# A hybrid attention and convolution layer: projection order, TensorE's order of work, and buffers of the first half changed

**Trace summary.** One profiled execution on the slowest core, in us unless ns is written; L12 is line 12 of the kernel. 1 busy time (PEld: TensorE's weight loads), 2 busy tenths in 40 slices (PEclk: granted clock), 3 DMA queues, 4 the chain that ended last, 5 costly groups with the idle time before them and its releaser, 6 DMA issues.

```text
span 960.1 us, 14730 instructions; the slowest of 8 cores (954.2 to 960.1 us)
## 1 busy us (share of the span) xinstructions
PE 863.3 (90%) x4448; PEld 400.2 (42%) x4448; DVE 545.3 (57%) x737; ACT 462.4 (48%) x674; POOL 182.4 (19%) x218
## 2 busy tenths in 40 slices
PE   0579779788988997999899999999999999999998
PEld 0334334343443443444344444444444444444443
DVE  4577545753563434234357888884266877778322
ACT  2253556586767776788624454543113444334000
POOL 3001032114104530000003233230002232331000
PEclk9999979999999999999999999999999999999999
DMA  8997463273202202955549878661785334331232
GB/s 169 184 199 173 80 118 78 47 142 55 37 21 60 74 33 60 226 141 156 170 109 209 149 120 132 109 115 44 201 214 133 68 72 81 66 67 23 88 131 88
DMA packets 54651, 106.63 MB, mean 111 GB/s; under 512 B 28592, under 2 KB 29872, under 8 KB 54192
## 3 DMA queue, kind: packets, MB, share of 16 engines
q0 software_dynamic: 13968, 47.73, 29.9%
q1 hardware_dynamic: 40608, 57.96, 21.1%
HBM read 129.29 MB, written 16.78 MB: 152 GB/s over the span
## 4 chain that ended last, share of the span: by engine, by line
PE 70%; DVE 8%; issue 8%; DMA 6%; ACT 5%; POOL 1%; ACTq 0%; DVEq 0%; SPq 0%; POOLq 0%
PE ps L698 23%; PE ps L577 19%; PE ps L715 16%; PE ps L664 5%; PE ps L681 4%; DMA arena<-w_ada 4%; DVE arena L1064 3%; DMA arena<-x 2%; DVE arena L1067 2%; ACT arena L808 2%; ACT arena L742 1%; DVE arena L962 1%; PE ps L668 1%; ACT arena L820 1%; DVE arena L911 0%
## 5 line engine op out<-in xcount | busy, mean ns | idle before, releaser
L698 PE MATMUL ps<-arena 128*128 128x512 bf16 x1408 | 307.3, 380 | 5.2 <-DVE arena L911 2.8
L577 PE MATMUL ps<-arena 128*128 128x512 bf16 x1016 | 260.4, 390 | 23.7 <-DVE arena L962 16.3
L698 PEld LDWEIGHTS ps<-arena 128*128 128x128 bf16 x1408 | 137.8, 98 | 173.2 <-issue 9.7
L808 ACT ACTIVATE arena<-ps 128x1024 bf16<-128x1024 f32 (+2 forms) x160 | 140.0, 894 | 51.0 <-PE ps L668 26.9
L577 PEld LDWEIGHTS ps<-arena 128*128 128x128 bf16 x1016 | 96.7, 100 | 141.9 <-issue 45.5
L715 PE MATMUL ps<-arena 128*128 128x512 bf16 x704 | 152.3, 379 | 0.8 <-DVE arena L1067 0.8
L1064 DVE SCALAR_TENSOR_TENSOR arena<-ps,arena 128x1023 f32<-128x1023 f32 x88 | 112.5, 1279 | 65.0 <-POOL arena L1178 32.5
L1067 DVE SCALAR_TENSOR_TENSOR arena<-ps,arena 128x1022 f32<-128x1022 f32 x88 | 112.7, 1281 | 9.5 <-DVE arena L1064 0.5
L837 ACT ACTIVATE arena<-ps,arena 128x1024 f32<-128x1024 f32 x88 | 96.1, 1107 | 39.7 <-PE ps L698 39.6
L715 PEld LDWEIGHTS ps<-arena 128*128 128x128 bf16 x704 | 68.8, 98 | 84.2 <-issue 1.3
L664 PE MATMUL ps<-arena 128*128 128x512 bf16 (+1 forms) x320 | 90.5, 354 | 8.7 <-ACT arena L808 8.4
(11 more groups left out here) (93 smaller groups left out, 650.6 us busy)
## 6 DMA issues: line engine op xcount, KB each, us to landing
arena<-w_up POOLq DMA_DIRECT2D x44, 512.0 KB, 6.6
arena<-x SPq DMA_DIRECT2D x32, 512.0 KB, 5.3
arena<-w_ada POOLq DMA_DIRECT2D x24, 512.0 KB, 7.8
arena<-x1d SPq DMA_DIRECT2D x24, 512.0 KB, 5.4
x1d<-arena SPq DMA_DIRECT2D x16, 512.0 KB, 2.9
out<-arena SPq DMA_DIRECT2D x16, 512.0 KB, 3.2
arena<-w_down POOLq DMA_DIRECT2D x22, 256.0 KB, 7.9
arena<-w_out SPq DMA_DIRECT2D x8, 512.0 KB, 3.7
```

Source lines behind the costliest of these rows:

```text
L577: ins = pe.matmul(bank(BANK[u]), lhs, rhs, start=kc == 0, stop=kc == 7)
L698: ins = pe.matmul(P[:, t2 * 512:(t2 + 1) * 512], UPAN[idx % 3][:, kc, gv * 128:(gv + 1) * 128], H2T[:, kc, hf * 1024 + t2 * 512:hf * 1024 ...
L808: act.activation(out=PT[i % 3][:, 0:width], in_=bank(BANK["s", i], 2)[:, 0:width], func=AF.Exp).then_inc(s["a_p"], 1)
```

**Old kernel.**

| | before |
|---|---|
| time, median of 3 runs | 963.23 us (962.13 to 963.81) |
| profiled execution's own span, slowest core | 960.1 us |
| spans of the eight cores | 954.2 to 960.1 us |
| TensorE busy | 863.3 us (90%) |
| VectorE busy | 545.3 us (57%) |
| ScalarE busy | 462.4 us (48%) |
| GpSimd busy | 182.4 us (19%) |
| chain that ended last | PE 70%, DVE 8%, issue 8%, DMA 6%, ACT 5% |

**Reference program.**

```python
mod = (c_act @ w_ada + b_ada)[:, None, :]
sh1, sc1, g1, sh2, sc2, g2 = jnp.split(mod, N_MOD, axis=-1)
h = rmsnorm(x, norm1_g) * (1 + sc1) + sh1
proj = h @ w_in
q, k, v, fg, xin, bg, cg = jnp.split(proj, IN_SPLITS, axis=-1)
q = rmsnorm(q.reshape(b, s, ATTN_HEADS, HEAD_DIM), q_norm_g)      # k likewise
logf = jax.nn.log_sigmoid((fg + b_forget).astype(jnp.float32))
attn = forgetting_attention(q, k, v, logf).reshape(b, s, ATTN_WIDTH)   # causal
conv = bg * causal_dwconv(cg * xin, conv_mix_w)
x = x + g1 * (jnp.concatenate([attn, conv], axis=-1) @ w_out)
h2 = rmsnorm(x, norm2_g) * (1 + sc2) + sh2
u_gate, u_val = jnp.split(causal_dwconv(h2 @ w_up, ffn_conv_w), 2, axis=-1)
return x + g2 * ((jax.nn.silu(u_gate) * u_val) @ w_down)
```

**Change tried.** The projections of a chunk are reordered: values, forget logits, keys, then queries, and the conv inputs last. Attention of chunk n now stands beside the conv inputs of its own chunk and the keys, queries and values of the next; attention of the last chunk stands beside that chunk's conv inputs and the output projection. The merge by proportion is replaced by a model of all five engines, run when the program is built: it has estimated durations, dependencies, PSUM banks and slots, and at each step TensorE takes from the list of projections or the list of heads the unit that can begin first; if both can begin within 0.12 us, a target share of attention decides. The same model orders the units of the other engines. In the engine programs: four slots for query and key copies instead of two, a buffer of its own for the copy of "cb" (it shared one with that of "cx") and for the squares of the norm (they shared one with the softmax denominators), the load of the query weights put ahead of the conv weights, and waits that follow the last reader of the hidden chunk, which is now "cb". The arena grows by 8,192 bytes per partition, and the scratch of GpSimd-issued DMAs is set to 8,192 bytes. The feed-forward list keeps its order on TensorE.

```diff
--- before.py
+++ after.py
@@ -15,7 +15,7 @@
 D_FF = 2816
 NJ = 22
 EPS = 1e-6
-ARENA_BYTES = 212736
+ARENA_BYTES = 220928
 
 SEMS = [
 
+def attention_units():
+
+    out = [("s", 0), ("s", 1)]
+    for i in range(len(ITEMS)):
+        if i + 2 < len(ITEMS):
+            out.append(("s", i + 2))
         out.append(("p", i))
     return out
...
+def keyed_units(tc):
+
+    main = [group(("v", 4 * tc + t4)) for t4 in range(4)] + [group(("fg", tc))] if tc else []
     main += [group(("qk", tc, 4))]
     main += [group(("qk", tc, n)) + [("fin", tc, n - 1)] for n in (5, 6, 7)]
+    main += [group(("qk", tc, 0)) + [("fin", tc, 7)]]
+    main += [group(("qk", tc, n)) + [("fin", tc, n - 1)] for n in (1, 2, 3)]
+    return main
+
+
+def conv_units(tc):
+
+    main = []
     for j in range(4):
-        main.append(group(("cx", tc, j)) + ([("fin", tc, 7)] if j == 0 else []) + group(("cc", tc, j)) + group(("cb", tc, j)))
-    main += [group(("qk", tc, 0))]
-    main += [group(("qk", tc, n)) + [("fin", tc, n - 1)] for n in (1, 2, 3)]
-    if tc:
-        main[0] = main[0] + [("fin", tc - 1, 3)]
-    out = []
-    for n, us in enumerate(main):
-        out += us + extra.get(n, [])
-    return out
-
-
...
+def streams():
+
+    heads = list(attention_units())
+    proj = []
+
+    def lane(main, extra):
+        out = []
+        for n, us in enumerate(main):
+            out += us + extra.get(n, [])
+        return out
+
+    proj += lane(keyed_units(0), {0: [("na", 4)], 1: [("nb", 4), ("na", 5)], 4: [("nb", 5), ("na", 6)]})
+    for tc in range(3):
+        extra = {}
+
+        def at(n, *us):
+            extra.setdefault(n, []).extend(us)
+
+        if tc == 0:
+            at(2, ("nb", 6), ("na", 7))
+            at(6, ("nb", 7))
         else:
+            at(7, ("ev", 4 * tc + 7))
+        if tc < 2:
+            for k, n in enumerate((13, 16, 19, 22)):
+                at(n, ("na", 4 * (tc + 2) + k))
+            for k, n in enumerate((11, 13, 15, 17, 19, 21, 23, 24) if tc == 0 else (1, 3, 5, 8, 10, 12, 15, 18)):
+                at(n, ("mod", 8 * tc + k))
+        else:
+            at(1, ("g1", 0))
+            at(2, ("g1", 1))
+            for k, n in enumerate((12, 13, 15, 16, 18, 19, 21, 23)):
+                at(n, ("fold", k))
+        proj += lane(conv_units(tc) + keyed_units(tc + 1), extra)
+    outs = lane(conv_units(3), {0: [("x5", 1)], 11: [("x5", 0)]})
 
     def out_tile(t):
         return group(("oa", t)) + group(("o", t))
 
-    outs += group(("oa", 0)) + [("fin", 3, 3)] + group(("o", 0)) + [("x5", 1)] + out_tile(1)
+    outs += out_tile(0) + out_tile(1)
...
-    order += [("x5", 0)] + merge(outs, attention_units(3), 1.0)
+    proj += outs
...
+def cost(u):
+
+    k = u[0]
+    if k in ("s", "p"):
+        return sum(0.004 + n * 0.00042 for _, _, n, _ in ITEMS[u[1]][3]) + (0.11 if k == "s" and ITEMS[u[1]][2] == "m" else 0.0)
+    if k == "ex":
+        return 0.10 + 0.000833 * ITEMS[u[1]][4]
+    if k == "ev":
+        return 2.1 if u[1] < 8 else 3.5
+    return {"h": 0.86, "v": 0.86, "fg": 0.86, "qk": 0.86, "cx": 0.86, "cc": 0.86, "cb": 0.86, "oa": 0.86, "o": 0.86, "fin": 0.22,
...
+    def follows(self, u):
+        k, a = u[0], u[1:]
...
+        if k == "s":
+            tc, h = ITEMS[a[0]][0], ITEMS[a[0]][1]
+            out = [(("qm", tc, h // 2), P), (("f3", tc), 3.2)] + [((("km" if tc else "kd"), tc, n), P) for n in (4, 5, 6, 7)]
+            return out + ([(("ex", a[0] - 2), P)] if a[0] >= 2 else [])
...
+    def begin(self, u, lowest):
+
+        t = self.ready(u)
+        if t is None:
+            return None
+        if u[0] in ("h", "fin", "nb", "mod", "g1", "g2"):
+            b = self.bank(u)
+            if b is None:
+                return None
+            t = max(t, b[0])
+        return max(t, lowest)
+
...
+        proj, heads, ffn = list(self.proj), list(self.heads), list(self.ffn)
+        pe = lambda u: ENGINE.get(u[0]) == "PE"
+        share = self.share(proj, heads)
+        spent = 0.0
+        given = 0.0
+        while proj or heads or ffn:
+            while proj and not pe(proj[0]):
+                self.note(proj.pop(0))
+            if not proj and not heads:
+                while ffn and not pe(ffn[0]):
+                    self.note(ffn.pop(0))
+                if not ffn:
+                    break
+            lanes = [x for x in (proj, heads) if x] or [ffn]
+            for _ in range(400):
+                self.others(self.free["PE"] + 0.01)
+                options = []
+                for lane in lanes:
+                    t = self.begin(lane[0], self.free["PE"])
+                    if t is not None:
+                        options.append((t, lane))
+                if options:
+                    break
+                self.others(self.next_time())
+            assert options, ([lane[0] for lane in lanes], self.free)
+            if len(options) == 2:
+                first = min(o[0] for o in options)
+                near = [o for o in options if o[0] <= first + 0.12]
+                if len(near) == 2:
+                    lane = heads if share(spent) >= given else proj
+                    t = [o for o in options if o[1] is lane][0][0]
+                else:
+                    t, lane = min(options, key=lambda o: o[0])
+            else:
+                t, lane = options[0]
+                if len(lanes) == 2 and t > self.free["PE"] + 0.05:
+
+                    self.others(t)
+                    other = lanes[0] if lane is lanes[1] else lanes[1]
+                    t2 = self.begin(other[0], self.free["PE"])
+                    if t2 is not None and t2 < t:
+                        t, lane = t2, other
+            u = lane.pop(0)
+            if lane is proj:
+                spent += cost(u)
...
+    def share(self, proj, heads):
+
...
+            stage[at] += cost(u)
+        work = [sum(cost(u) for u in heads if ITEMS[u[1]][0] == tc) for tc in range(4)]
+        x = stage[0]
+        marks.append((x, 0.0))
+        for tc in range(4):
+            x += stage[tc + 1]
+            y += work[tc]
+            marks.append((x - LEAD[tc], y))
+
+        def due(spent):
+            for (x0, y0), (x1, y1) in zip(marks, marks[1:]):
+                if spent <= x1:
+                    return y0 + (y1 - y0) * max(0.0, spent - x0) / (x1 - x0)
+            return marks[-1][1] + 1.0
+        return due
+
+
+LEAD = (2.0, 2.0, 2.0, 0.0)
+
+
...
+def build_sequence():
+
+    model = Model()
+    out = prologue() + model.run()
+    return [("gt",) + u[1:] if u[0] == "gp" else u for u in out]
 
 
@@ -412,7 +836,7 @@
 
 
 def build_nc():
-    nc = bass.Bass("TRN2", target_bir_lowering=False)
+    nc = bass.Bass("TRN2", target_bir_lowering=False, dynamic_dma_scratch_size=8192)
     Dm = {}
 
     def din(name, shape, dt=F32):
@@ -449,6 +873,7 @@
 
 
         O_WIN, O_HT, O_KPAD, O_VP, O_QPAD, O_MIX = 0, 51328, 67712, 100480, 125056, 133248
+        O_MORE = 212736
         O_PT, O_X, O_XN, O_QC, O_RS, O_SQ, O_XS, O_Z, O_AV, O_FE, O_FF, O_HI, O_FT, O_RD, O_SMALL = (
             166016, 172160, 180352, 184448, 188544, 192640, 194688, 196736, 198792, 200840, 202888, 204936, 205960,
             206984, 209032)
@@ -471,11 +896,12 @@
         PT = [view(O_PT + i * 2048, [128, 1024], BF16) for i in range(3)]
         X = [view(O_X + i * 4096, [128, 1024], F32) for i in range(2)]
         XN = [view(O_XN + i * 2048, [128, 1024], BF16) for i in range(2)]
-        QC = [view(O_QC + i * 2048, [128, 512], F32) for i in range(2)]
+        QC = [view((O_QC, O_QC + 2048, O_MORE, O_MORE + 2048)[i], [128, 512], F32) for i in range(4)]
         RS = [view(O_RS + i * 2048, [128, 512], F32) for i in range(2)]
         SQ = [view(O_SQ + i * 1024, [128, 512], BF16) for i in range(2)]
-        SQJ = view(O_RD, [128, 1024], BF16)
+        SQJ = view(O_MORE + 4096, [128, 1024], BF16)
         XS = view(O_XS, [128, 512], F32)
+        BS = view(O_MORE + 6144, [128, 512], F32)
         Z = view(O_Z, [128, 514], F32)
         AV = view(O_AV, [128, 512], F32)
         FE = view(O_FE, [128, 512], F32)
@@ -736,9 +1162,6 @@
 
                     if t >= 1:
                         act.wait_ge(s["a_ssq"], t)
-                    g = before(u, "el")
-                    if g:
-                        act.wait_ge(s["v_norm"], g)
                     act.activation(out=SQJ, in_=tile_of(t), func=AF.Square, accum_out=SSQ[:, t:t + 1]).then_inc(s["a_ssq"], 1)
                     act.wait_ge(s["a_ssq"], t + 1)
                     act.activation(out=RSTD[:, t:t + 1], in_=SSQ[:, t:t + 1], func=AF.Ln, bias=EPSV,
@@ -770,7 +1193,7 @@
                         act.wait_ge(s["a_sq"], k - 2)
                     if u[1]:
                         act.wait_ge(s["v_qc"], k - 8)
-                        act.activation(out=SQ[k % 2], in_=QC[k % 2], func=AF.Square).then_inc(s["a_sq"], 1)
+                        act.activation(out=SQ[k % 2], in_=QC[k % 4], func=AF.Square).then_inc(s["a_sq"], 1)
```

(102 more changed lines are left out.)

358 lines of the change are left out of this document (352 added, 6 removed), and 4 rows, old and new, of the table k.

**Forecast.** TensorE was taken as the bound from 60 to 476 us; 16 (slots) + 10 (choice) + 3 (clock) - 4 (new waits) = 25 us saved, giving 938 us, between 918 and 962 us.

**Outcome.** Change in run time: -1.4%.

The changed kernel takes 949.4 us (948.39 and 950.45) against 963.06 us before: ratio 0.9861, 95% interval 0.9843 to 0.9878, some 13.4 us less. (The median over all four of its runs, 968.67 us, is not used: in two of them one die ran at a lower clock.) The forecast was 938 us, between 918 and 962 us.

The account below looks back on a forecast made before the run.

Parts of the forecast that it names:

- The bound: From 60 to 476 us TensorE is the bound, busy 218.4 of 256 us and 148.2 of 160 us, idle 49.4 us.
- The four slots: Query and key copies out of PSUM: four slots take most of TensorE's 24.0 us of waits away, counted at 16 us.
- the slot wait: On VectorE, the 690 ns copy stands waiting 19.3 us for GpSimd's key multiplication, which holds one of two slots.
- Choice among ready units: Of the remaining 25 us of TensorE idle time, choosing what is ready, with conv beside the last attention, saves 10.
- A higher granted clock: At a clock of 0.96, 218.4 us of matmuls lose some 9 us; fewer gaps give back 3.
- the allowance of 4 us for new waits: The new order adds waits of its own, estimated at 4 us, since engines follow fixed lists with guessed durations.
- The way to a slower end: First 60 us, DMA busy 0.97: smaller scratch or mistimed attention delays weights and chunks, some 973 us; chance of slower 0.14.
- The feed-forward half: The feed-forward half is left as it is; no gain was counted there.

**Why the direction was right and the gain half of the forecast.**

The main cause. TensorE bounds the first half of the kernel, and the change takes idle time from it by two of its parts: four slots for the query and key copies, with the smaller DMA scratch that makes room for them; and lists made by a model of all engines, with the two buffers of their own that came with it and were not tried apart. The third part, the new order of the projections, with the place of attention and the earlier load of the query weights that go with it, gives time back. With the four slots alone the kernel took 953.05 us, 0.9903 of before; with slots and model but the old order of projections 939.22 us, 0.9746; with all three 0.9861. So the new order costs some 11 us of the 24 us that the other two parts gain. With four slots but lists merged by proportion as before, the new order made the kernel slower than before, 1.0172.

Below, lost time of TensorE is the time passed less what the matmuls done in it take at full clock, as the median over the eight cores; it holds idle time and lowered clock.

Point by point:

- The bound was TensorE between 60 and 476 us: right. Lost time after 110 us and up to 480 us fell from 66.5 to 43.7 us. Of these 22.8 us the opening took back 13.1 us, and the whole kernel is 13.4 us faster.
- The four slots were to save 16 us of the 24.0 us for which TensorE waited for the copy of a query or key. Alone they save 9.3 us of the kernel's time (1 - 0.9903 of 963 us). The reading of the slot wait was right: the 19.3 us for which VectorE stood in front of the copy until GpSimd had written a key went to nothing. The step from there to TensorE was too large: with four slots alone 14.8 us of TensorE's waits for the copy stayed. With the whole change 8.6 us stayed, a fall of 15.4 us that looks like the 16 us counted, but 6.2 us of it came with the new lists and not with the slots.
- Choice among ready units "with conv work beside the heavy last attention" was to save 10 us. This step failed, because it took two parts of the change for one gain. The model, with its two buffers, gave 15 us beyond the slots (0.9903 to 0.9746 of 963 us) with no conv beside the last attention, where TensorE then lost 4.1 us between 360 and 480 us instead of 20.5 us; with the conv there it lost 2.1 us. The conv thus brought 2 us in that stretch, and between 300 and 480 us as a whole the kernel with it lost more, 16.7 us against 12.3 us.
- A higher granted clock between 60 and 476 us was to give back 3 us. It gave nothing: the clock was 0.95 from 60 to 316 us (0.96 before) and 0.98 from 316 to 476 us (0.99 before); from 60 to 110 us, where the new stalls stand, it was 0.83 (0.93 before). With the old order it was 0.97 and 0.99.
- The new order itself was given no price, and the allowance of 4 us for new waits was far too small: it costs 11 us. In the opening, from 60 to 110 us, TensorE loses 21.7 us instead of 8.6 us (13.0 us with the model and the old order); between 300 and 360 us 14.6 us instead of 7.1 us (8.2 us).
- The way to a slower end that was named, at some 973 us, was that a smaller DMA scratch or a mistimed start of attention delays weights and chunks while the loads are running. A mistimed opening did come, at a price of 13 us and not of the 35 us between 938 and 973 us; but what was mistimed were the norms and transposes of row tiles, and not attention. The weights did not come later: on core 3 in both runs the last of the first eight modulation panels landed at 45.4 us (45.5 before) and the key weights at 51.9 us (52.3).
- The feed-forward half was taken as unchanged, and its list on TensorE is. It gained 4.1 us between 800 and 880 us, and did so in each of the four kernels whose lists the model made (0.9 to 1.0 us lost), in none of the three others (3.7 to 5.1 us).

So the forecast's direction came from the right bound and the right wait, and that the time lies inside its range is in part luck: the slots brought 9.3 us where 16 were counted, the model with its buffers 15 us where choice and conv were to bring 10, the new order took 11 us where 4 were allowed, and nothing is left for the 3 us of the clock; the second miss makes up for part of the others.

How the opening loses time is to be read in ScalarE's own order. Its timeline in the changed kernel (start us, us, engine, line, operation, operands, idle time before and its releaser), with lines between left out; L1165 and L1170 begin and end the norm of a row tile of x, L1199 is the square and L1207 and L1209 are the norm of a key or query projection:

```profile
75.44 1.04 ACT L1165 ACTIVATE arena<-arena 128x1024 bf16<-128x1024 f32 x1
...
77.05 0.20 ACT L1170 ACTIVATE arena<-arena 128x1 f32<-128x1 f32 x1
83.16 1.06 ACT L1165 ACTIVATE arena<-arena 128x1024 bf16<-128x1024 f32 x1 [5.90 <-DMA arena<-x]
...
84.79 0.20 ACT L1170 ACTIVATE arena<-arena 128x1 f32<-128x1 f32 x1
84.99 0.60 ACT L1199 ACTIVATE arena<-ps 128x512 bf16<-128x512 f32 x1
85.48 0.68 ACT L1207 ACTIVATE arena<-ps,arena 128x512 f32<-128x512 f32 x1
```

and TensorE's in the same stretch, where L1003 is a projection, L1027 the transposes of a row tile and L1058 a sum of squares:

```profile
73.38 0.38 PE L1058 MATMUL ps<-arena 128*128 128x512 bf16 x1
78.44 1.01 PE L1027 MATMUL ps<-arena 128*128 128x128 bf16 x8 [4.68 <-DVE arena L1321]
79.24 1.91 PE L1003 MATMUL ps<-arena 128*128 128x512 bf16 x4
...
82.66 0.63 PE L1058 MATMUL ps<-arena 128*128 128x512 bf16 x1
```

TensorE's list has the transposes of row tile 5 (78.44 us) ahead of three query projections, whose weights were there, and waits 4.68 us for them. They wait for the norm of that tile, which ScalarE's list has behind the last key norm and begins at 75.44 us, though the rows of x had landed at 65.2 us. ScalarE's list then has the norm of row tile 6 ahead of the query norms; x for that tile lands at 83.0 us, and ScalarE stands idle for 5.90 us. The sum of squares that the first query norm needs comes from TensorE at 82.66 + 0.63 = 83.29 us, but the norm begins at 85.48 us, behind row tile 6. The model had given the norm of tile 6 a start of no earlier than 72.2 us, about when these rows landed in the kernel before (72.0 us on core 3); it began at 83.16 us. An engine that follows a fixed list cannot go round such an error: with eight units of these lists moved, so that projections and norms that are ready stand ahead, the kernel took 942.77 us instead of 949.4 us. That is not the whole loss of the opening, which still came to 20.1 us between 60 and 110 us, of which 3.2 us only stand for work that had been done before 60 us. The trace of that kernel shows the same fault one tile earlier: moved forward, the norm of row tile 5 (L1174) now stands in ScalarE's list ahead of the square of a key (L1208), waits for rows of x, and TensorE waits for the square:

```profile
65.19 1.06 ACT L1174 ACTIVATE arena<-arena 128x1024 bf16<-128x1024 f32 x1 [2.81 <-DMA arena<-x]
67.86 0.59 PE L1067 MATMUL ps<-arena 128*128 128x512 bf16 x1 [3.86 <-ACT arena L1208]
```

No run took this one away as well.

At 352 us the second part of the loss shows as one wait of 3.5 us of the scores for a normalised query, the longest of the four that sum to 8.5 us. With queries last in front of the next chunk's attention, the chain projection, copy, square, norm, multiplication and copy of the forget rows lies open whenever the model's times for it are short. In the run with model and old order no such wait is above 1.0 us. One time in the chain was far off: of two multiplications of a query (L1398) one took 2.72 us beside a GpSimd multiplication of 2.61 us that scales rows of the output weights (L1587), and the pair 3.72 us, where the next pair took 1.51 us:

```profile
348.12 3.72 DVE L1398 SCALAR_TENSOR_TENSOR arena<-arena 64x512 bf16<-64x512 f32 x2 [1.33 <-ACT arena L1209]
348.68 2.61 POOL L1587 TENSOR_TENSOR arena<-arena 128x1024 bf16<-128x1024 f32 x1
352.60 0.38 PE L1090 MATMUL ps<-arena 128*128 128x512 bf16 x1 [3.54 <-DVE arena L1403]
```

The same instruction takes 2.72 to 2.73 us on each of the eight cores, and TensorE's wait behind it is 3.5 to 4.1 us there, so some 2 us of that wait stand for the longer instruction. No run moved that multiplication away, and that the chain is the whole of the 6.4 us between the two kernels there is argued from the waits, not shown by a run.

In the second feed-forward half the order on GpSimd differs. VectorE's first convolution step waits for a small addition on GpSimd (L1178 before, L1602 after), and TensorE waits for VectorE. The rows of VectorE from 716 to 885 us and of TensorE from 790 to 885 us, before:

```profile
DVE arena L1064 <- POOL arena L1178: 32.5, 13, 3.5
```

```profile
PE ps L698 <- DVE arena L1067: 2.5, 4, 0.6
PE ps L715 <- DVE arena L1067: 0.8, 1, 0.8
```

and of VectorE after, where TensorE has no wait left in that stretch:

```profile
DVE arena L1488 <- POOL arena L1602: 21.8, 19, 2.8
```

In GpSimd's list of before the addition stands behind a large multiplication that itself waits for VectorE, by 48.4 us in all in that stretch; in the list that the model made those waits are 10.4 us (L1627). Two of GpSimd's lines of before:

```profile
800.58 2.34 POOL L1203 TENSOR_TENSOR arena<-arena 128x1024 bf16<-128x1024 f32 x1 [5.31 <-DVE arena L1067]
802.89 0.19 POOL L1178 TENSOR_TENSOR arena<-arena 128x2 f32<-128x2 f32 x1
```

That this order is the cause is read from these rows; no run changed it alone.

**What to carry to other kernels.**

Price each part of a change on its own row. A reordering that is meant to feed one starved stretch moves the starvation elsewhere; here it cost 11 us, with 8.7 us more lost time of TensorE in the opening, where work depends on loads, and 6.4 us more between 300 and 360 us, while choosing among ready units in the old order already filled the stretch it was meant for. A wait behind a missing buffer slot says how long the copy stood, not how much of the engine that waits for it will come free: 19.3 us of VectorE's idle time were worth 9.3 us of the kernel. And a list built from estimated times is only as good as its estimate of when loads land: a row norm planned for 72.2 us at the earliest began at 83.16 us and held up, on its engine, all that stood behind it.

**What the runs showed of the hardware.**

The granted clock fell where TensorE had gaps, and added to their price. Between 60 and 72 us of the changed kernel TensorE was busy for 7.3 of 12 us after an idle stretch of 4.7 us, and the mean granted clock there was 0.72, where full is 2.4 GHz; before, with 9.5 of 12 us busy, it was 0.86. So the rows of idle time alone understate a stall. Two lines of TensorE's timeline there, the first right behind the stall:

```profile
66.01 3.62 PE L1003 MATMUL ps<-arena 128*128 128x512 bf16 x8
...
69.71 1.89 PE L1003 MATMUL ps<-arena 128*128 128x512 bf16 x8
```

The same eight matmuls took 3.62 us and then 1.89 us, as at half and at full clock. The Trainium skill, "TensorE: Matmul & The Clock Gate" (Part 1: The HAM clock gate), says that a gate passes 1.2 GHz to the array when it has been idle and 2.4 GHz when it has been busy; this trace agrees, by those 3.62 and 1.89 us.

A load that was issued while others were under way took far longer behind two more transfers. The DMA engines are busy for 0.99 of the first 60 us, and on core 3 a row tile of x issued at 63.1 us, behind two transfers of the forget rows, landed at 81.5 us, after 18.4 us; in the kernel before the same tile was issued at 60.2 us, ahead of the forget rows, and landed at 72.0 us, after 11.9 us. No run changed the place of the forget rows alone.

VectorE was held up beside GpSimd. Up to 480 us, on the eight cores of the changed kernel together, 376 VectorE instructions ran at the same time as arithmetic on GpSimd, and 65 of them took over a quarter and 0.1 us longer than the median of their line and shape; of the 3,060 others none did. The 79 copies of a query or key out of PSUM (L1386) among the 376 were not stretched.
